# A hybrid decoder step on one core: where page numbers and turned rows are fetched, and which bank and half come first

### What does this kernel compute?

```python
xn = rms_norm(h, norm_w)
rq, rf, ri, rg, aq, ak, av, ag = split(xn @ w_in)          # 8 groups of 512 columns
# recurrent heads (4, state 128x128), per row t:
#   f = lb + (1-lb)*sigmoid(rf);  S = diag(f) S + (1-f) ri^T;  o = S^T rq
y_rec = rms_norm(o) * silu(rg)
# attention heads (4): (softmax(Q1 K1^T) - lam * softmax(Q2 K2^T)) V, causal
y_att = rms_norm(o_att) * (1 - lam_init) * silu(ag)
out = rms_norm(h + concat(y_rec, y_att) @ w_out)
```

### What was edited?

Four things move; no instruction is dropped or added.

- `late_slots`: the second values read of a tile goes ahead of V2, V4 ahead of K4, the read of the next values between K5 and K6, the turned rows behind K7. The new order: K0 V0 K1 [read more keys] K2 [read more values] V2 K3 V4 K4 [read next keys] K5 [read next values] K6 V6 K7 [turned x].
- `out_quarter`: quarters 0 and 1 write bank 1 and wait for `g_ev`, quarters 2 and 3 write bank 0 and wait for `v_ev`.
- `b_tile` and `beside_level`: in tile 1 the second half of the gate's projection stands in the front instead of at level 0.
- End of the first stage: `turned_x(0)` is issued ahead of slot 5 of tile 14 instead of ahead of slot 2 of tile 15, `turned_x(1)` ahead of slot 5 of tile 15 instead of behind its last slot.

```diff
--- before.py
+++ after.py
@@ -930,10 +930,10 @@
                 if quarter == 0:
                     pe.wait_ge(yT_ev, after(2 * t + 2, ONE_ON))
                     pe.wait_ge(wO, 32)
+                    pe.wait_ge(g_ev, t + 2)
+                elif quarter == 2:
                     pe.wait_ge(v_ev, t + 2)
-                elif quarter == 2:
-                    pe.wait_ge(g_ev, t + 2)
-                b = quarter // 2
+                b = 1 - quarter // 2
                 for c in range(4 * (quarter % 2), 4 * (quarter % 2) + 4):
                     mm = pe.matmul(PS[0:rows, b, :], yTs[:, c, 0:rows], Wo[:, c, b * G:(b + 1) * G], start=(c == 0), stop=(c == DC - 1))
                 if quarter == 3:
@@ -967,7 +967,8 @@
                         d_sum(g)
                 else:
                     if l == 0:
-                        project_half(t, 3, 1)
+                        if t > 1:
+                            project_half(t, 3, 1)
                         value_quad(it, 2, g)
                     elif l in (1, 2):
                         project_half(t, 2, l - 1)
@@ -996,6 +997,8 @@
                         turned_half(n, 0, 1)
                     value_quad(t + NT, 0, g)
                     project_half(n, 3, 0)
+                    if n == 1:
+                        project_half(n, 3, 1)
                 if not first:
                     pe.wait_ge(ya_load, 16 * t)
                     y_transposes(t - 1)
@@ -2325,19 +2328,19 @@
                 key_pair(it, 1, keys[2:4])
                 more_keys = page_numbers(16 * it + 8, 8)
                 key_pair(it, 2, keys[4:6])
+                more_values = page_numbers(16 * (it - 4) + 8, 8)
                 value_pairs(it, 2, values[4:8])
                 key_pair(it, 3, keys[6:8])
-                more_values = page_numbers(16 * (it - 4) + 8, 8)
+                value_pairs(it, 4, more_values[0:4])
                 key_pair(it, 4, more_keys[0:2])
-                value_pairs(it, 4, more_values[0:4])
+                keys = page_numbers(16 * (it + 1), 8) if t + 1 < NT else None
                 key_pair(it, 5, more_keys[2:4])
-                keys = page_numbers(16 * (it + 1), 8) if t + 1 < NT else None
+                values = page_numbers(16 * (it - 3), 8) if t + 1 < NT else None
                 key_pair(it, 6, more_keys[4:6])
+                value_pairs(it, 6, more_values[4:8])
+                key_pair(it, 7, more_keys[6:8])
                 if t + 2 <= NT:
                     turned_x(t + 2)
-                values = page_numbers(16 * (it - 3), 8) if t + 1 < NT else None
-                value_pairs(it, 6, more_values[4:8])
-                key_pair(it, 7, more_keys[6:8])
                 return keys, values
 
             load_tail(sp, xbuf, ax_in)
@@ -2362,8 +2365,6 @@
             with sp.Fori(4, NT - 2) as it:
                 slots(it, ORDER_K, lambda: next_x(it))
 
-            slots(NT - 2, ORDER_K)
-
             def turned_x(t):
 
                 if t == 0:
@@ -2378,9 +2379,8 @@
                 elif t == NT:
                     sp.dma_start(xbuf[:, 0:DC * TR], xT_dram[NT, :, 0:DC * TR]).then_inc(x_in[0], 16)
 
-            slots(NT - 1, ORDER_K, lambda: turned_x(0))
-            turned_x(1)
-
+            slots(NT - 2, ORDER_K, lambda: turned_x(0), 5)
+            slots(NT - 1, ORDER_K, lambda: turned_x(1), 5)
 
             keys, values = page_numbers(16 * NT, 8), page_numbers(16 * (NT - 4), 8)
             for t in range(NT):
```

### What did one profiled run look like?

The page is one execution under the profiler, slowest core; times in us unless marked ns, Lnnn a source line. Parts: engine busy times, 40 slices in busy tenths (PEclk is TensorE's granted clock), DMA queues, the critical chain, the costliest instruction groups (busy, mean ns, idle before and its releaser), DMA issues.

```text
span 2180.8 us, 33601 instructions
## 1 busy us (share of the span) xinstructions
PE 1952.5 (90%) x10618; PEld 1227.8 (56%) x10618; DVE 1610.8 (74%) x3464; ACT 514.6 (24%) x1274; POOL 230.9 (11%) x443
## 2 busy tenths in 40 slices
PE   7899999987988898897778999999989998899887
PEld 4445445543544445456555776676657776677543
DVE  3588777776777777876677877778778876788853
ACT  2223333332443343343300111111101111011110
POOL 1000121111111111120130000000000000000021
PEclk9899999999999899999988999999999999999978
DMA  6354466534534334454355554555545554555664
GB/s 227 106 166 154 154 215 204 188 116 145 168 126 145 111 121 145 150 203 155 119 196 163 171 181 138 179 184 171 170 159 169 170 178 131 179 183 170 187 219 123
DMA packets 165766, 356.66 MB, mean 164 GB/s; under 512 B 21040, under 2 KB 25920, under 8 KB 165600
## 3 DMA queue, kind: packets, MB, share of 16 engines
q1 hardware_dynamic: 131536, 240.41, 34.1%
q0 software_dynamic: 34064, 114.19, 15.9%
HBM read 322.52 MB, written 32.00 MB: 163 GB/s over the span
## 4 chain that ended last, share of the span: by engine, by line
PE 58%; DVE 19%; SPq 8%; issue 7%; DMA 5%; ACT 2%; POOLq 0%; POOL 0%; DVEq 0%; ACTq 0%
PE PT L421 15%; PE PS L826 9%; SPq L2293 6%; PE PS L807 5%; DMA Vt<-in_cache_v_dram 5%; PE PD L559 5%; PE PS L503 5%; PE PO L527 4%; DVE sc L1553 3%; DVE Kt L1548 3%; SPq L2300 2%; PE PT L512 2%; DVE negm L1569 2%; PE PS L938 1%; PE PS L704 1%
## 5 line engine op out<-in xcount | busy, mean ns | idle before, releaser
L421 PE MATMUL PT<-W,xT 128*128 128x512 f32 x960 | 439.2, 606 | 1.3 <-ACT xT L1154 1.3
L1548 DVE TENSOR_TENSOR Kt<-Kt,qb 128x1024 f32<-128x1024 f32 x256 | 312.3, 1220 | 13.2 <-DMA Kt<-in_cache_k_dram 13.1
L1553 DVE TENSOR_REDUCE sc<-Kt 128x16 f32<-128x1024 f32 x256 | 312.1, 1219 | 8.0
L421 PEld LDWEIGHTS PT<-W,xT 128*128 128x128 f32 x960 | 180.2, 196 | 196.6 <-issue 194.4
L938 PE MATMUL PS<-region 128*128 128x512 f32 x512 | 233.5, 599 | 5.4 <-ACT Pr L1442 5.0
L1191 ACT ACTIVATE Pr<-PS,negm 128x512 f32<-128x512 f32 (+7 forms) x192 | 165.4, 865 | 167.0 <-DVE negm L1567 149.1
L559 PE MATMUL PD<-Vt,pst 128*8 128x512 f32 x912 | 128.3, 635 | 70.6 <-DMA Vt<-in_cache_v_dram 70.6
L527 PE MATMUL PO<-region,PTs 128*128 128x128 f32 x1088 | 149.4, 289 | 25.2 <-issue 24.6
L527 PEld LDWEIGHTS PO<-region,PTs 128*128 128x128 f32 x1088 | 138.1, 201 | 43.6 <-issue 32.1
L1569 DVE TENSOR_REDUCE negm<-PS 128x1 f32<-128x640 f32 (+3 forms) x64 | 65.4, 1021 | 128.1 <-PE PS L503 128.1
L503 PE MATMUL PS<-region,Q 64*128 64x512 f32 (+3 forms) x640 | 146.4, 569 | 8.1 <-ACT Pr L1191 8.1
(11 more groups left out here) (405 smaller groups left out, 2699.4 us busy)
## 6 DMA issues: line engine op xcount, KB each, us to landing
Kt<-in_cache_k_dram SPq DMA_DIRECT2D x512, 256.0 KB, 3.2
Vt<-in_cache_v_dram SPq DMA_DIRECT2D x264, 256.0 KB, 3.6
Vt<-in_cache_v_dram POOLq DMA_DIRECT2D x192, 256.0 KB, 4.3
W<-in_w_in_dram SPq DMA_DIRECT2D x4, 2048.0 KB, 18.9
xT_scratch<-xT POOLq DMA_DIRECT2D x16, 512.0 KB, 6.1
W<-in_w_in_dram POOLq DMA_DIRECT2D x4, 2048.0 KB, 10.4
region<-in_x_prompt_dram POOLq DMA_DIRECT2D x16, 448.0 KB, 4.2
out_dram<-region POOLq DMA_DIRECT2D x16, 448.0 KB, 3.4
```

The costliest lines, as they stand in the source:

```text
L421: mm = pe.matmul(Pj, xT[:, c, :], W[:, b, c, :], start=(c == 0), stop=(c == DC - 1))
L1548: link(ve.tensor_tensor(kp, kp, qb[:, :].unsqueeze(1).to_broadcast([P, 2, G]), ALU.mult))
L1553: ve.tensor_reduce(sc[:, g % 2, bass.ds(r16, 2), :].rearrange("p a c -> p (a c)"), kp.rearrange("p a (c d) -> p (a c) d", d=64), X, ALU.ad ...
```

### How fast was the old version?

| | |
|---|---|
| median of 3 runs | 2189.02 us (2188.37 to 2190.45) |
| the profiled execution's own time | 2182.45 us |
| its span, first to last instruction | 2180.8 us |
| PE busy | 1952.5 us (90%), 10618 matmuls |
| DVE busy | 1610.8 us (74%) |
| ACT, POOL busy | 514.6 us (24%), 230.9 us (11%) |
| mean granted TensorE clock | 0.951 of full speed |
| moved by DMA | 356.66 MB, 164 GB/s over the span |
| chain that ended last | PE 58%, DVE 19%, SP 8%, issue 7%, DMA 5% |

### Did it help?

Change in run time: -2.3%.

The changed kernel takes 2137.28 us in the median of four runs (2132.21 to 2138.13) against 2188.69 us before (four runs); the ratio is 0.9766, with a 95% interval of 0.9740 to 0.9792. Forecast were 2132 us, in a range of 2121 to 2152. The profiled execution took 2132.21 us with a span of 2130.6, 50.2 less than the span before.

The account below looks back on a forecast made before the run. TensorE, 90% busy, was held mainly by late Vt pages, with VectorE the second bound. Terms 28.9 + 1.8 - 1.5 + 15.9 + 4 + 2 + 3.6 + 2.0 = 56.7 us gave 2125.7 profiled, 2132 with the offset; range 2121 to 2152.

Parts of the forecast that it names:

- The order, ordinary tiles: Second stage, eleven ordinary tiles: V6 issued 4.9 us earlier removes the whole slot-6 stall, 28.9 us, plus 1.8 of slow matmuls.
- the 1.5 us charged for late key pages: Second stage, K6's pages landing just before VectorE needs them: a loss of 0.1 us in each of 15 tiles.
- Opening tiles: Tiles 4, 8 and 12: VectorE's stand before the state update shrinks to a necessary 1.7 us, gaining 15.9 us.
- The banks: Output projection, eleven ordinary tiles: the 0.33 us wait on ScalarE's copy goes, gaining 3.6 us.
- Tile 0: Tile 0 of the second stage: VectorE's 8.67 us stand before the update shrinks, gaining 4 us, between 3.4 and 7.0.
- Tile 1: Tile 1 of the second stage: moving half the gate's projection in front fills TensorE's stand for the norm, gaining 2 us.
- End of the first stage: Start of tile 15: TensorE's 9.29 us wait for turned x goes, but VectorE's wait for K0 limits the gain to 2.0.
- (a): Rival: V6 is still late behind both reads of page numbers, 16 to 24 us less gain, 2148 to 2156; chance 0.15.
- (b): Rival: second-stage key pages K5 and K6 land late, VectorE waits 4.6 us per tile, slower at 2195; chance 0.03.
- (c): Rival: tile 0's x load collides with a weights load in tile 14, the 2.0 us gain is lost, 2139; chance 0.05.
- (d): Rival: the reorder does nothing, V6 being held by quad 4's use and not the reads, 2183; chance 0.03.
- The clock: Tiles 4, 8 and 12 may end at half rate, making the sum up to 8.7 us smaller, 2141; no chance given.

### Why was the prediction right, and where it was not?

**The order, ordinary tiles.** Right in mechanism and size: 28.9 - 2.5 (tile 1's) + 1.8 = 28.2 of stall and its clock for ten tiles, measured 28.6 under the order alone (579.40 - 550.78). V6's 4.9 us earlier came out to a tenth. Its room of 1 us was 1.6, K6's 0.3 us some 1, so the 1.5 us charged for late key pages were not paid: in the second stage DVE waits for no Kt page at all. (The upper bound of that charge, 2.0 us a tile, should have been 1.7 by its own terms: 2.0 of later landing less 0.3 of room.)

**Opening tiles.** 15.9 forecast, 14.7 measured. The necessary stand taken as 1.7 us is 1.93 in tiles 8 and 12, where the granted clock was 1.00 from the last quad on, and 2.68 in tile 4, where it was 0.72.

**The banks.** 3.6 forecast, 0.29 x 11 = 3.2 measured under the new order, and nothing under the old one. The sum had it as a term of its own; it is one only once the stall at slot 6 is gone.

**Tile 0.** 4 forecast, 5.1 here; seven more traces with the order ended it after 68.8 to 74.5 us where it was 77.0. But the four kernels with the old order ended it after 72.4 to 78.1 us, and within both groups the time goes with the granted clock of the last 70 us: 0.85 in the three traces under 70 us, 0.81 in the five from 71.9 to 74.5, and with the old order 0.83 at 72.4 and 0.78 from 77.0 on. So the value lies within the forecast's bounds of 3.4 and 7.0, and how much of it is the order's and how much the clock's is not shown.

**Tile 1: the step that failed.** "The mid-tile values read ahead of V2 ends at about the time at which quad 0 has been used, and V2 has 2 us of room." That is so in tiles with turned halves in front (in tile 5 quad 0 was done at 1450.2 and V2 left at 1450.4); tile 1 has none, and its quad 0 was done some 12 us before V2 could leave. The gate in front made it worse, by taking 3.6 us of cover from V2. 2.5 + 2 were forecast, -0.8 came, and the run with V2 ahead shows that 5.0 more were to be had. Behind it stands the sentence on the gate that "it brings no wait of its own", which the run with the gate alone refutes with 4.62 us.

**End of the first stage: the second.** "2.0 us gained, not 9.3". It was right that PE's 9.29 us bring almost nothing, and wrong that a rest remains: DVE waits for K0 just as long, PE waits for DVE, and the two runs with the turned x moved show nothing. The runs with the weights load moved show that the whole wait was that load's.

Of the forecast's 56.7 us 50.2 came in the profiled execution: tile 1 is 5.2 short and the first stage 5.7, of which 3.7 are chance, and the 3.0 at the end, which nobody forecast, are the clock's luck and hide a part of this. With each of the rest right to about 1 us, the profiled 2132.21 us stand 6.5 above the 2125.7 forecast. The median stands 5.3 above 2132, for it is 5.1 above the profiled time, and not the 6.6 that were carried along.

**The rivals.** (a) fell: no slot-6 wait remains. (b) fell: no tile waits for Kt. But its mechanism was 1 us away, where the text only gave the point, 3.9 us of wait, at which the whole change would be slower. (c) fell: the interval with the load in tile 14 is 78.35 us against 78.49. (d) fell with the order alone.

**The clock.** The forecast's 15.9 us assumed full speed, with the rule from the Trainium skill ("TensorE: Matmul & The Clock Gate", Part 1), that half rate is the default and where it strikes varies from run to run, as the alternative, 2141. The openings took neither side alone: 14.7 us came, and in five traces with the same openings the three tiles sum to 198.8 to 202.0 us. The rule's second half agrees: in two executions of the changed kernel, on two chips, tile 12 took 68.38 and 70.12 us, at mean granted clocks of 0.95 and 0.93. (The single trace that the prediction had could show only that it varies from tile to tile.) Where the stalls are gone the clock hardly matters: in the eight traces with the full new order the ordinary tiles of each agree to 0.2 us, tile 14 aside, which is up to 0.7 longer. Where PE still stands, in the openings, tile 0 and the end, the same work varied by 4.3 to 5.7 us.

### What carries over to other kernels?

When one queue's program both reads numbers and issues transfers, write down for each transfer when its buffer is free and when the queue reaches it, tile by tile, the unusual tiles above all: here the one tile without turned projections in front gained nothing, because of a new wait of 7.3 us. A wait taken off an engine is worth its length only if nothing else on that engine waits later for something that doesn't move; measure small edits on top of the big one. And when a transfer is late beside a bulk load, move the bulk load.

### What did the runs show of the hardware?

A stall of PE can cost more than its length, by a varying amount. In the five kernels with late V6 (the one with the read ahead of K6, whose stalls are split, is left out) the eleven ordinary tiles hold stalls of 1.8 to 4.1 us; from the start of the late quad to the update, which takes 4.3 to 4.4 us at full clock, it took 5.7 to 7.3 us in 1 of 11 tiles in the kernel before, 3 with the turned x moved, 6 with the banks swapped, 8 with the gate moved and 9 with the second read ahead of V6. The mean granted clock of that stretch was 0.57 to 0.75 in these 27 tiles and 1.00 in the 28 others. A stall of 2.00 us was followed by the lower clock (tile 5 before), one of 3.38 us was not (tile 2 before). The stalls summed to 28.9, 30.7, 33.7, 31.3 and 32.9 us. In the eight traces with the full new order it did not happen once in an ordinary tile. The spans of the five kernels were 2180.8, 2190.8, 2189.6, 2197.8 and 2196.6 us. That the clock made the banks alone 0.5% slower is read from these traces, with a mean granted clock over all runs of 0.942 against 0.947 in the kernel before beside them; it was not tested by itself.
